# RWKV-7 recurrence: the carried state multiplied head by head on 64 rows of TensorE

### Which function is being tuned?

```python
def rwkv7_step(state, inp):
    r, w, k, v, a, b = inp
    sa = jnp.einsum('bhij,bhj->bhi', state, a)
    state = state * w[:, :, None, :] + sa[..., None] * b[:, :, None, :] + v[..., None] * k[:, :, None, :]
    y = jnp.einsum('bhij,bhj->bhi', state, r)
    return state, y
...
    _, y = lax.scan(rwkv7_step, jnp.zeros((B, H, N, N), f32), xs)
```

### What was edited?

`z`, its mask product on GpSimd and its semaphores are gone; `zc` gets two buffers, one for even and one for odd chunks. In "rhs" each pair's product of 128 rows by 128 columns becomes two products of 64 rows by 64 columns, one a head: first the four of the upper 64 rows, then a wait of TensorE for its own `first_heads`, then the four of the lower rows. Both heads' products still load a table 128 columns wide (`rows[..., SA:SA + C]`). In "Y" each pair's product becomes two, each on 64 rows and 64 columns of the array, without a wait.

```diff
-        U = each("U", [P, GP, P]); z = each("z", [P, GP, 2, HD]); zt = each("zt", [P, GP, HD]); zc = each("zc", [P, GP, HD])
+        U = each("U", [P, GP, P]); zt = each("zt", [P, GP, HD]); zc = twice("zc", [P, GP, HD])
...
-                def spread_state(i, g):
-
-                    pool.wait_ge(zc_ready[g], CREDIT + i)
-                    wait_filled(pool, g, i - 1, "Y" if full(i - 1) else "rhs")
-                    G.tensor_tensor(z[g][:, :, :, :], zc[g][:, :, :].unsqueeze(2).to_broadcast([P, GP, 2, HD]), by_half,
-                                    ALU.mult).then_inc(z_ready[g], 1)
...
-                    dve.wait_ge(z_ready[g], CREDIT + i - 1)
-                    V.tensor_tensor(zc[g][:, :, :], zt[g][:, :, :], fac[g][:, :, :].to_broadcast([P, GP, HD]), ALU.mult)\
+                    V.tensor_tensor(zc[g][i % 2][:, :, :], zt[g][:, :, :], fac[g][:, :, :].to_broadcast([P, GP, HD]), ALU.mult)\
                      .then_inc(zc_ready[g], 1)
...
                     elif name == "rhs":
-                        pe.wait_ge(z_ready[g], CREDIT + i)
-                        for p in range(GP):
-                            mm = T.matmul(by_pair(b[:, 0, :])[:, p, :], rows[i % 2][:, g * GP + p, SA:SA + C],
-                                          z[g][:, p, :, :].rearrange("p e d -> p (e d)"),
-                                          start=False, stop=False, skip_group_check=True)
+                        pe.wait_ge(zc_ready[g], CREDIT + i)
+                        for h in range(2):
+                            d = slice(h * HD, (h + 1) * HD)
+                            if h == 1:
+                                pe.wait_ge(first_heads[g], i + 1)
+                            for p in range(GP):
+                                mm = T.matmul(by_head(b[:, 0, :])[:, 2 * p + h, :], rows[i % 2][d, g * GP + p, SA:SA + C],
+                                              zc[g][i % 2][d, p, :], start=False, stop=False, skip_group_check=True)
+                            if h == 0:
+                                mm.then_inc(first_heads[g], 1)
                         mm.then_inc(filled[SOL][g], 1)
...
                             out = by_pair(b[:, 0, :])[:, p, :]
-                            T.matmul(out, z[g][:, p, :, :].rearrange("p e d -> p (e d)"), owns[i - FIRST][:, g * GP + p, SR:SR + C],
-                                     start=True, stop=False, skip_group_check=True)
+                            for h in range(2):
+                                d = slice(h * HD, (h + 1) * HD)
+                                T.matmul(out[d, :], zc[g][i % 2][d, p, :], owns[i - FIRST][d, g * GP + p, SR:SR + C],
+                                         start=True, stop=False, skip_group_check=True)
```

More of the change, by code:

```diff
@@ L1297, in recur @@
         m16_ready, m_lo_ready, tT_ready, sum_ready = (of_group(n) for n in ("m16_ready", "m_lo_ready", "tT_ready", "sum_ready"))
-        fac_ready, zc_ready, z_ready = (of_group(n) for n in ("fac_ready", "zc_ready", "z_ready"))
+        fac_ready, zc_ready = (of_group(n) for n in ("fac_ready", "zc_ready"))
+        first_heads = [sem(f"first_heads{g}") for g in range(NG)]
         masks = sem("masks"); cleared = sem("cleared")
@@ L1416, in _ @@
                 wait_set_up(pool)
-                by_half = k.ones_head[:, 0:P:HD].unsqueeze(1).unsqueeze(3).to_broadcast([P, GP, 2, HD])
                 def begin_inverse(i, g):
@@ L1465, in do @@
                         add_parts(i, g)
-                    elif name == "tok" and i > 0:
-                        spread_state(i, g)
                     elif name == "gate" and full(i):
@@ L1628, in do @@
                         dve.wait_ge(zc_ready[g], CREDIT + i)
-                        V.tensor_tensor(zt[g][:, :, :], zc[g][:, :, :], b[:, 0, 0:GP * HD].rearrange("p (a t) -> p a t", t=HD),
+                        V.tensor_tensor(zt[g][:, :, :], zc[g][i % 2][:, :, :], b[:, 0, 0:GP * HD].rearrange("p (a t) -> p a t", t=HD),
                                         ALU.add).then_inc(took["dve"][SOL][g], 1)
@@ L1632, in do @@
                             next_state(i + 1, g)
-                for t in att_b + att_k + att_rb + att_rk + z + zc + u16:
+                for t in att_b + att_k + att_rb + att_rk + zc[0] + zc[1] + u16:
                     V.memset(t[:], 0.0).then_inc(cleared, 1)
```

### What did one profiled run look like?

The page is one execution under the profiler, slowest core; times in us unless marked ns, Lnnn a source line. Parts: engine busy times, 40 slices in busy tenths (PEclk is TensorE's granted clock), DMA queues, the critical chain, the costliest instruction groups (busy, mean ns, idle before and its releaser), DMA issues. The chain is left out here.

```text
span 1606.5 us, 36587 instructions; the slowest of 8 cores (1580.9 to 1606.5 us)
## 1 busy us (share of the span) xinstructions
PE 1344.4 (84%) x15026; PEld 1192.6 (74%) x15026; DVE 980.0 (61%) x1526; ACT 795.2 (49%) x1436; POOL 550.1 (34%) x465
## 2 busy tenths in 40 slices
PE   1699899988889999463999999999999836599996
PEld 0588788887777888362888888898877615599885
DVE  3337786688887420644666666766666423467776
ACT  2456666765754211321676666666645312343433
POOL 4113331333553321323344344444424210034342
PEclk9999999999999999785999999999999957799998
DMA  5324543245577643147122212222212128065650
GB/s 133 79 53 113 122 103 96 86 121 135 137 166 207 173 126 98 60 148 232 35 76 82 74 62 82 81 72 104 82 38 71 40 48 228 6 181 168 185 170 27
DMA packets 158050, 172.66 MB, mean 107 GB/s; under 512 B 8942, under 2 KB 141246, under 8 KB 157886
## 3 DMA queue, kind: packets, MB, share of 16 engines
q1 hardware_dynamic: 157886, 170.32, 37.4%
HBM read 116.69 MB, written 53.61 MB: 106 GB/s over the span
## 5 line engine op out<-in xcount | busy, mean ns | idle before, releaser
L893 PE MATMUL pK<-mix,weights 128*128 128x256 f32 x1536 | 237.0, 306 | 19.3 <-issue 18.4
L893 PEld LDWEIGHTS pK<-mix,weights 128*128 128x128 f32 x1536 | 210.6, 198 | 27.5 <-issue 18.8
L1424 POOL TENSOR_TENSOR tT<-att_b,start 128x1024 f16<-128x1024 f32 x32 | 76.0, 2373 | 257.5 <-PE bank_sol L1755 187.6
L1571 DVE CAST_PREDICATED t<-lower,bank_inv 128x512 f16<-128x512 uint32 x128 | 90.7, 708 | 119.2 <-PE bank_inv L1737 119.0
L1514 ACT ACTIVATE u<-bank_inv 128x512 f16<-128x512 f32 x192 | 114.7, 597 | 60.3 <-PE bank_inv L1718 49.5
L1894 POOL TENSOR_TENSOR w_split<-w_raw,w_split 128x1024 fp32r<-128x1024 f32 x22 | 77.4, 3516 | 194.9 <-ACT w_split L2017 194.9
L488 POOL TENSOR_TENSOR out_rows<-kk,ex 128x256 f32<-128x256 f32 x64 | 50.5, 788 | 240.3 <-ACT ex L606 222.2
L497 POOL TENSOR_TENSOR mix<-mix_raw,mix 128x1024 fp32r<-128x1024 f32 x30 | 82.6, 2752 | 123.3 <-ACT mix L547 123.3
L1571 DVE CAST_PREDICATED tT<-upper,bank_inv 128x512 f16<-128x512 uint32 x128 | 90.3, 706 | 10.2 <-PE bank_inv L1737 10.1
L953 PE MATMUL pX<-weights,mix 128*128 128x512 f32 x384 | 92.8, 399 | 0.0
L953 PE MATMUL pK<-weights,mix 128*128 128x512 f32 x384 | 92.5, 399 | 0.0
(11 more groups left out here) (283 smaller groups left out, 3601.8 us busy)
## 6 DMA issues: line engine op xcount, KB each, us to landing
scratch_rows<-out_rows SPq DMA_DIRECT2D x64, 386.0 KB, 3.8
rows<-scratch_rows SPq DMA_DIRECT2D x32, 772.0 KB, 4.4
w_raw<-in_ffn_w_in_dram SPq DMA_DIRECT2D x44, 512.0 KB, 5.4
w_raw<-in_ffn_w_out_dram SPq DMA_DIRECT2D x22, 512.0 KB, 6.7
xb<-in_x_dram SPq DMA_DIRECT2D x8, 1024.0 KB, 10.3
y_normed<-yT SPq DMA_DIRECT2D x8, 1024.0 KB, 10.2
vals<-values SPq DMA_DIRECT2D x32, 256.0 KB, 4.7
yT<-y_normed SPq DMA_DIRECT2D x7, 1028.0 KB, 9.1
```

Of the source, the lines that this page charges most:

```text
L893: mm = T_.matmul(pK[p % 2][:, 0:T], wk[:, x, p, q, :], mix[tt % 2][:, y, q, :], start=(q == 0 and j == 0), stop=(q == KC - 1 and j == 2))
L1424: G.tensor_tensor(tT16[g][i % 2][:, :, :], att_b[g][:, :, :], start[:, :].unsqueeze(1).to_broadcast([P, GH, C]), ALU.mult).then_inc(tT_rea ...
L1571: V.copy_predicated(halves_of_heads(table, m, part), halves(mask.bitcast(u32), m, part).unsqueeze(1).to_broadcast([P, GH, HC // m, m]), b. ...
```

### What were the times without the change?

| | before |
|---|---|
| time, median of 3 runs | 1631.53 us (1600.16 to 1672.53) |
| the profiled execution | 1608.46 us |
| its span, slowest of 8 cores | 1606.5 us |
| TensorE products busy | 1344.4 us (84%) |
| VectorE busy | 980.0 us (61%) |
| ScalarE busy | 795.2 us (49%) |
| GpSimd busy | 550.1 us (34%) |
| the recurrence | about 740 to 1300 us |

### What was predicted before the run?

TensorE was taken to bound the recurrence: 1.9 + 0.4 + 0.1 - 1.14, about 1.3 us, 32 times, 42 us; with some 4 us off the output, about 35 us over 1604 us. Likeliest 1637 us, range 1612 to 1660.

### What happened to the run time?

The kernel now needs 2.3% more time.

The changed kernel takes 1643.57 us (median of 5 runs, 1638.31 to 1672.14), the kernel before 1608.66 us in the same comparison. The ratio is 1.0234, with a 95% interval of 1.0197 to 1.0272: slower by 2.3%, about 37 us. That it became slower is clear of the noise; that it is by more than 2% is not quite, as the interval begins at 1.0197. Some executions, of whatever kernel, are slow ones at a lower clock; the ratios here are of fast runs alone and the medians of all runs, so the ratio counts where the two differ.

The account below looks back on a forecast made before the run.

Parts of the forecast that it names:

- TensorE sets the pace of the recurrence: In the recurrence TensorE is busy 375.31 of 400 us; the longer state products add about 1.3 us, 32 times: 42 us.
- A table of 64 rows costs as much as one of 128: Right hand side: each half product still loads a table 128 columns wide; 16 instructions at the full-array pace take 1.95 us.
- No overlap between the halves: Right hand side: all four upper products come first, so the 16 instructions take about 1.9 us, not the alternating 1.16 us.
- The drain: Between the halves TensorE waits for its own result: about 0.4 us for end, signal and a new load.
- the switch to half tiles and back: Around the state's products of the right hand side, changing tile shape may cost 0.1 us more.
- The state's share of the output: In the output, two quarter-array products replace each full one and may overlap; of 13.0 us, some 4 may go.
- Removing the work of GpSimd: GpSimd's spread tiles, about 32 us, are off the path; removal returns next to nothing, at best shortening 9.7 us of waits.
- The strongest way to the other side: 64-row tables load at the paired 1.16 us, waits hide the drain, GpSimd's earlier start saves 8 us: 1598 us.
- The total: Whole kernel: about 35 us more, likeliest 1637 us; slower by over 2%: 0.52, within 2%: 0.44, faster: 0.04.

### Why was the prediction right, and which terms were off?

In what follows the recurrence is the stretch from the first to the last start of the products that add the carried state to the right hand side, median of 8 cores, and a group is these products of one chunk and 8 heads.

The main cause of the measured slowdown, 1608.66 to 1643.57 us, is that the products of the two halves of the array run one after the other. The order and the wait of TensorE for itself each cause about half of that. With the same products alternating between the halves and no wait (the odd heads' products in another bank and left out of the sum), the recurrence took 498.7 us. With the order and the wait of the change it takes 539.0 us, and it took 497.3 us in the kernel before. That is 40.3 of the 41.7 us lost. The rest, 1.4 us, holds the half tiles' own small costs less the small gain in the output. No run changed the bank alone; the instructions of the lower half follow each other every 0.112 us in either bank, so no cost of the bank shows beside the wait that was put in for it.

**TensorE sets the pace of the recurrence, so its added time is added in full.** Right. TensorE was busy for 375.31 of 400 us before and for 378.94 after. A group of 1.14 us became one of 2.26 us. Up to the next group it went from 0.97 us to 1009.34 - 1007.15 = 2.19 us, and the group ahead took 0.33 us up to its start instead of 0.24. That is 1.31 us more. 31 times that is 40.6 us, and the last group itself is 1.13 us longer from first to last start, which makes the measured 41.7 us. I had 1.3 us and 42 us. The agreement is closer than the parts are. On core 3, where the granted clock stayed at its full level (2.4 GHz) all through the recurrence, this stretch grew by 37.7 us, from 497.5 to 535.2 us; in its last five intervals, which hold the output, it grew by 0.8 to 1.1 us each and not by 1.31. On the other seven cores the clock fell for 3.4 to 10.2 us in all, and the stretch took 1.8 to 5.3 us more than on core 3. So about 3 of the 41.7 us are clock, which I had not counted.

**A table of 64 rows costs as much as one of 128, since its 128 columns have to be loaded.** Right. Instructions of a group followed each other every 0.112 us in both kernels. With tables cut to 64 columns this fell to 0.058 us, and with 32 moving columns in place of 64 it stayed at 0.112 us. The Trainium skill, TensorE: Matmul & The Clock Gate, section "LDWEIGHTS (loading the stationary operand)", says that a load takes time by its columns and not by the contraction rows; these three numbers agree.

**No overlap between the halves in the order of the change.** Right for the change as it stands, but not for the reason I gave. I put it down to the order, four upper and then four lower. With the wait taken out and the order kept, a second series of eight starts, which can only be the lower half, began 0.501 us after the first upper one, while upper ones were still to start, and the group took 1.33 us from first to last start instead of 1.99. It is the wait that makes the order strict. The order without the wait costs 517.1 - 498.7 = 18.4 us of the recurrence, and the wait 539.0 - 517.1 = 21.9 us more. By my terms, the kernel without the wait would have lost 31 x (1.9 + 0.1 - 1.14) = 26.7 us; it lost 517.1 - 497.3 = 19.8 us. I had taken the wait for a small term beside the order, and it is the larger of the two.

**The drain was priced at 0.4 us, the switch to half tiles and back at 0.1 us.** Both terms were mis-sized, and in opposite directions. A wait of the same kind put into the full products of the kernel before cost 8.4 us of the recurrence, 0.27 us each. In the changed kernel the pause leaves 0.329 us between the starts on its two sides in place of 0.112, so 0.22 us more. The switch ahead costs 0.09 us, and the one behind about 0.06 us (the next group starts 1.03 us after the first instruction of the alternating half products, and 0.97 us after that of the full ones). My sum of 1.9 + 0.4 + 0.1 = 2.4 us stands against 1.14 + 1.31 = 2.45 us measured. It came out right by luck: the pause and the switch are 0.2 us smaller and 0.05 us larger than I had them, which leaves about 2.1 us for the sixteen instructions one after the other in place of 1.9.

The wait is there because both heads' products add into the same bank. The Trainium skill, TensorEngine Tiling (Array Packing), section "Restrictions and Gotchas", says that different row tiles cannot access one PSUM bank at the same time and that software must see to it. No run here shows what happens otherwise; the runs without the wait wrote the halves to two banks.

**The state's share of the output saves 4 us.** Too high by a factor of three: its products went from 13.0 to 11.7 us of busy time. I had let the quarter-array products overlap. They do, two starting 0.007 us apart, but each pair of heads is followed by products of another tile shape, and the next one starts 0.366 us after the first of them where it was 0.419 us: 0.05 us for each of 24 pairs.

**Removing the work of GpSimd gives nothing back.** Right. With the block diagonal tile still made and waited for, 31.8 us of GpSimd, the recurrence of the changed kernel took 537.8 us against 539.0 us. The strongest way to the other side, a paired pace with the drain hidden and 8 us from GpSimd, was open only to another kernel: with alternating halves in two banks the time was 1604.45 us, level with before, and still not the 1598 us named. The 8 us of GpSimd did not show in any run.

**The total.** I counted from 1604 us and took 35 us in place of 42, for the gain in the output and what else might hide a part. The recurrence lost 41.7 us; the whole kernel, by the ratio of 1.0234, about 37 us. What lies behind the recurrence took 329.6 us in place of 332.7 us, about 3 us less, with a spread over the cores of the same size; no run says why. So the 35 us were near, but not for the reason given, since the output gave 1.3 us. 1637 us was forecast and 1643.57 us measured, within the range of 1612 to 1660 us, from a median of before of 1608.66 us.

### What carries over to other kernels?

Splitting a block diagonal product into its halves can pay only if the halves run at the same time. Here they did so in full when the products alternated between the row halves, with their results in different banks and no wait between them; even then, with tables of full width, this kernel only broke even (1604.45 against 1608.26 us), because the loads of the tables set the pace. The zero half of the block diagonal tile cost TensorE nothing here, as the table had to be loaded anyway, and the 31.8 us of work taken from GpSimd, which held nobody up, gave nothing back. Before adding a wait of TensorE for itself, count the overlap across it and not just its pause: the wait cost 21.9 us here, and of these only some 8 us (an estimate, from the same wait among full products, 8.4 us) are the pause.

### What did the runs show of the hardware that was not expected?

- Without a wait, products for the other half of the array overlap with those issued before them: of 16 instructions issued as eight upper and eight lower, a second series of eight began 0.501 us after the first, ahead of the last three of it. The records do not name the half; that the second series is the lower half is read from its spacing, which repeats the first. Why it begins only 0.501 us in stays open. The group took 1.33 us from first to last start, between 1.99 us (with the wait) and 0.84 us (alternating).
- Fewer moving columns made the kernel slower. With 32 in place of 64 in the state's products, the granted clock went from 1.00 (2.4 GHz) down to 0.53 in a window of 2 us behind the group, close to its lower level of 1.2 GHz, and back; it did so behind 22 to 25 of the 32 groups on every core. Before it fell, TensorE had run the 16 narrow products with the wait in their middle. The recurrence took 569.5 us instead of 539.0 us. Why it fell stays open.
- The changed kernel itself lost a little clock too. On one core it read 1.00 from 760 to 1160 us, but 0.59 from 754 to 762 us and 0.58 from 1218 to 1222 us. Six of eight cores had such a fall between 1218 and 1270 us, in the chunks that hold the output, where the way from one group to the next then took 1.5 us more (26.15 in place of 24.68 us). With GpSimd's tile still made, six cores had one there too. In the kernel before, and in those without the wait or with the halves alternating, no core had one behind 1200 us in the recurrence. What brings these falls on stays open.
